# Seven products in the down product: the sums of weights formed a pair ahead in two buffers, six raw slots, products emptied at once, norm rows loaded late

## What was changed

- `RAW_SLOTS` goes from 4 to 6. The loads of the start are still issued in fours (`FIRST_LOADS`).
- `mixed` becomes two buffers of two tiles each. They lie in `scratch`, where the two norm rows are; the pairs of tiles use them in turn.
- `mix_weights` of a pair is done before the low half of the unit that stands four units ahead of the pair's first: the first pair's before U12, the second's before S0, the third's before S4, the fourth's before S8.
- In `take_seven`, on ScalarE and VectorE, a finished product is added (or copied) before `freed` of its unit, not after it. The split of the last up job's token sums moves from after unit 1 of the seven to after unit 3, that of the others from after unit 1 of the next up job to after unit 2.
- SyncE loads the rows `mlp_post` and `norm_a` in the last super-step: the first after the low half of its S15, with the tiles of D0 to D3 issued before it, the second after the tile of D7. VectorE waits for GpSimd's last scaled row before the super-steps begin.
- Before the up product the fifth unit is begun early too, and VectorE scales two pieces of the second half instead of one. Its splits of the turned pieces 2 and 3 of the first half come after one more low half.

```diff
-RAW_SLOTS = 4
+RAW_SLOTS = 6
+FIRST_LOADS = 4
-BEGUN = {"up": ((0, 1, 2), (3,)), "pool": ((0, 4, 1, 2), (3,))}
+BEGUN = {"up": ((0, 1, 2), (3, 4)), "pool": ((0, 4, 1, 2), (3,))}
...
-        mixed = sb("mixed_weights", [P, 2, UNIT])
...
+        mixed = scratch[:, 0:4 * UNIT].rearrange("p (b a n) -> p b a n", b=2, a=2)
...
                 if job in seven:
+                    if r not in mix_buffer:
+                        mix_buffer[r] = len(mix_buffer) % 2
+                        mix_ahead_of[n - len(PAIR_ORDER)] = r
...
-            loads(RAW_SLOTS - 1)
+            loads(FIRST_LOADS - 1)
...
-            e.wait_ge(*taken.at((proj[-1].id, 1)))
-            load_row(0, "mlp_post", t["mlp_post_gain"][0])
-            e.wait_ge(*row_gained.at(("up", 1, 3)))
-            load_row(1, "norm_a", t["norm_a_2"][0])
             through(up[1][-1])
...
+            loads(seven[-1].last + 4)
+            e.wait_ge(*low_done.at(seven[-1].last))
+            load_row(0, "mlp_post", t["mlp_post_gain"][0])
+            loads(down[-1][-1].last)
+            load_row(1, "norm_a", t["norm_a_2"][0])
...
-                    by_pool = name == "up" and (half, c) != (1, 0)
+                    by_pool = name == "up" and (half == 0 or c > 1)
...
             def units_after_up(s, c, job):
                 for n in range(job.at, job.last + 1):
                     freed(n)
-                    if n == job.at + 1:
+                    if n == job.at + 2:
                         split_sums(s, c)
...
             def take_seven(s):
                 job = seven[s]
                 for n in range(job.at, job.last + 1):
-                    freed(n)
-                    if n == job.at + 1:
-                        split_sums(s, len(up[s]) - 1)
                     for part in parts_ended_by(job, n) if s else ():
...
+                    freed(n)
+                    if n == job.at + 3:
+                        split_sums(s, len(up[s]) - 1)
...
                     kind, r = units[n]
-                    if r + 1 in read_from and read_from[r] == read_from[r + 1] == n:
+                    if n in mix_ahead_of:
                         e.wait_ge(*low_done.at(n - 1))
-                        mix_weights(r)
+                        mix_weights(mix_ahead_of[n])
...
-                if half == 1 and c == 0:
+                if half == 1 and c < 2:
...
             lows(after + 6)
+            e.wait_ge(*row_gained.at(("up", 1, 3)))
...
-                    for c in range(half, len(PIECES)):
+                    for c in range(2 * half, len(PIECES)):
```

More of the change, by code:

```diff
@@ L323, in build @@
         units, raws, read_until, read_from = [], [], {}, {}
+        mix_ahead_of, mix_buffer = {}, {}
         in_bank = [None] * 6
@@ L451, in source_of @@
                 return raw[:, (r + 1) % RAW_SLOTS, WIDE:]
-            return mixed[:, 0 if kind == OUTER else 1, :]
+            return mixed[:, mix_buffer[r], 0 if kind == OUTER else 1, :]
         def part_of(job):
@@ L520, in sync @@
                 e.dma_start(dst, src).then_inc(*vectors_ready.inc("vectors", by=16))
-            loads(SPLIT_SLOTS + RAW_SLOTS - 2)
+            loads(SPLIT_SLOTS + FIRST_LOADS - 2)
             through(begun[-1])
@@ L1040, in scalar @@
                 if n > 0:
-                    highs(min(n, RAW_SLOTS - 1))
+                    highs(min(n, FIRST_LOADS - 1))
             squares_of_x(1, slice(0, 4))
@@ L1479, in mix_weights @@
                 lower_left, lower_right = raw[:, a, WIDE:], raw[:, b, WIDE:]
-                outer = mixed[:, 0, :].rearrange("p (a n) -> p a n", a=2)
-                inner = mixed[:, 1, :].rearrange("p (a n) -> p a n", a=2)
+                outer = mixed[:, mix_buffer[r], 0, :].rearrange("p (a n) -> p a n", a=2)
+                inner = mixed[:, mix_buffer[r], 1, :].rearrange("p (a n) -> p a n", a=2)
                 e.wait_ge(*raw_ready[a].at(r))
@@ L1567, in vector @@
             for n, _ in enumerate(turned("mix", 0, "a", 1)):
-                lows(min(n, RAW_SLOTS - 1))
+                lows(min(n, FIRST_LOADS - 1))
             mean_squares("mix", 1, ("mix", 1, 3))
             scale_rows("mix", 1, 0, "mix_pre")
-            lows(RAW_SLOTS)
+            lows(FIRST_LOADS)
             run_all(turned("mix", 1, "a", 0))
@@ L1772, in vector @@
             lows(after)
-            for c in range(len(PIECES)):
-                turned_piece("up", 0, c)
+            turned_piece("up", 0, 0)
+            turned_piece("up", 0, 1)
             lows(after + 1)
+            turned_piece("up", 0, 2)
+            turned_piece("up", 0, 3)
             post_norm(1)
```

## The computation

```
# first block: a gated convolution mixer, then the MLP
o = einsum("bse,ed->bsd", mixed, w_out)            # 2048 x 2048
h = h + rms_norm(o, mix_post_gain)
m = rms_norm(h, mlp_pre_gain)
z = square(relu(einsum("bsd,df->bsf", m, w_up)))   # 2048 x 8192
z = einsum("bsf,fd->bsd", z, w_down)               # 8192 x 2048
h = h + rms_norm(z, mlp_post_gain)
# second block: a pooling layer (w_in_a, w_grp_a, w_out_a) behind
# rmsnorm(h, norm_a), then dilated window attention (w_k, w_v, w_in_b, w_out_b)
```

## The kernel as it stood

| | before |
|---|---|
| median of three runs | 2121.94 us |
| the profiled execution | 2121.56 us |
| its span, first to last instruction | 2119.5 us |
| mean granted clock of TensorE | 0.979 of full |
| TensorE busy with matmuls | 2021.8 us, 95% |
| VectorE | 1568.7 us, 74% |
| ScalarE | 1085.1 us, 51% |
| GpSimd | 114.7 us, 5% |
| the queue of the loads | 56.2% of 16 engines |

### Its profile

How to read it: one execution, slowest core, us unless ns; L and a number is a source line. 1 busy time by engine, 2 the same in 40 slices (tenths; PEclk the granted TensorE clock), 3 DMA queues, 4 the chain that set the end, 5 groups by cost and what they waited for, 6 DMA issues and landing times.

```text
span 2119.5 us, 28539 instructions
## 1 busy us (share of the span) xinstructions
PE 2021.8 (95%) x11261; PEld 1755.9 (83%) x11261; DVE 1568.7 (74%) x1951; ACT 1085.1 (51%) x1485; POOL 114.7 (5%) x152
## 2 busy tenths in 40 slices
PE   8999999798989898989898999999999999999998
PEld 7999988686868686868777888888888888888887
DVE  6999867858677776767688776548467788888764
ACT  6666564554444444444455555537444444545543
POOL 0000003111111020202020000000000000000000
PEclk9999999999999998999999999999999999999999
DMA  7655565564655545464634766556666555455673
GB/s 263 191 179 179 176 232 162 188 207 163 184 162 156 188 150 188 131 207 130 210 118 135 223 190 212 191 172 228 205 186 187 152 175 167 145 166 161 194 251 110
DMA packets 305639, 382.19 MB, mean 180 GB/s; under 512 B 11674, under 2 KB 237242, under 8 KB 303969
## 3 DMA queue, kind: packets, MB, share of 16 engines
q1 hardware_dynamic: 305360, 380.30, 56.2%
q10 hardware_dynamic: 144, 0.07, 0.0%
HBM read 376.12 MB, written 4.19 MB: 179 GB/s over the span
## 4 chain that ended last, share of the span: by engine, by line
PE 83%; DVE 8%; DMA 3%; issue 2%; ACT 2%; SPq 0%; POOL 0%; ACTq 0%; POOLq 0%; DVEq 0%
PE job_banks L623 30%; PE job_banks L626 15%; PE job_banks L709 8%; PE job_banks L710 8%; PE job_banks L711 8%; DVE weights_low L1503 4%; PE job_banks L595 3%; PE job_banks L596 3%; PE job_banks L594 3%; DMA raw_weights<-in_w_down 3%; PE aux_banks L914 1%; ACT weights_high L985 1%; DVE mixed_weights L1484 1%; DVE mixed_weights L1487 1%; DVE mixed_weights L1490 1%
## 5 line engine op out<-in xcount | busy, mean ns | idle before, releaser
L1503 DVE TENSOR_TENSOR weights_low<-raw_weights,weights_high 128x1024 fp32r<-128x1024 f32 (+1 forms) x696 | 822.0, 1201 | 389.9 <-ACT weights_high L985 385.9
L985 ACT ACTIVATE weights_high<-raw_weights 128x1024 fp32r<-128x1024 f32 (+1 forms) x696 | 711.0, 1036 | 523.6 <-PE job_banks L626 178.5
L623 PE MATMUL job_banks<-act_a,weights_high 128*128 128x512 f32 (+1 forms) x1992 | 589.6, 381 | 2.8 <-DVE act_a L1527 2.4
L626 PEld LDWEIGHTS job_banks<-act_a,weights_low 128*128 128x128 f32 x1880 | 348.2, 188 | 76.3
L626 PE MATMUL job_banks<-act_a,weights_low 128*128 128x256 f32 (+1 forms) x1880 | 368.6, 277 | 0.0
L623 PE MATMUL job_banks<-act_b,weights_high 128*128 128x512 f32 x1024 | 326.9, 400 | 0.0
L623 PEld LDWEIGHTS job_banks<-act_a,weights_high 128*128 128x128 f32 x1992 | 301.3, 189 | 4.6 <-issue 3.2
L709 PE MATMUL job_banks<-weights_high,act_b 128*128 128x512 f32 x480 | 194.7, 406 | 46.2 <-DVE wide_rows L1855 39.2
L626 PEld LDWEIGHTS job_banks<-act_b,weights_low 128*128 128x128 f32 x1024 | 192.3, 188 | 45.2
L626 PE MATMUL job_banks<-act_b,weights_low 128*128 128x256 f32 x1024 | 201.6, 278 | 0.0
L710 PE MATMUL job_banks<-weights_low,act_b 128*128 128x512 f32 x480 | 192.4, 401 | 0.0
(11 more groups left out here) (190 smaller groups left out, 2499.6 us busy)
## 6 DMA issues: line engine op xcount, KB each, us to landing
raw_weights<-in_w_up SPq DMA_DIRECT2D x128, 512.0 KB, 3.8
raw_weights<-in_w_down SPq DMA_DIRECT2D x128, 512.0 KB, 4.6
raw_weights<-in_w_in_b SPq DMA_DIRECT2D x128, 512.0 KB, 4.1
raw_weights<-in_w_in SPq DMA_DIRECT2D x80, 512.0 KB, 3.7
raw_weights<-in_w_in_a SPq DMA_DIRECT2D x64, 512.0 KB, 4.9
raw_weights<-in_w_out SPq DMA_DIRECT2D x32, 512.0 KB, 4.5
raw_weights<-in_w_out_a SPq DMA_DIRECT2D x32, 512.0 KB, 4.4
raw_weights<-in_w_v SPq DMA_DIRECT2D x32, 512.0 KB, 4.2
```

The lines of the kernel that those rows point to most:

```text
L623: made = e.matmul(o_both, wh[:, k, f * P:(f + 1) * P], rhs, start=opens, stop=False)
L626: made = e.matmul(o[:, 0, low_toks], wl[:, k, f * P:(f + 1) * P], x[:, first + kt, 0, low_toks], start=False, stop=kt == job.tiles - 1)
L985: e.activation(high[:, s, 0:width], source_of(n), ACT.Copy).then_inc(*high_done.inc(n))
L1503: e.tensor_tensor(low[:, s, 0:width], source_of(n), high[:, s, 0:width].bitcast(F32), ALU.subtract).then_inc(*low_done.inc(n))
```

## Expected

TensorE was taken as the bound, its waits ending in VectorE's order. Six middle super-steps 50.6, first 8.0, last 2.5 and small edits 0.4 sum to 61.5 us less: 2060 us (chance 0.60), range 2044 to 2080.

## Measured

The kernel now needs 3.5% less time.

| | before | after |
|---|---|---|
| median (range, runs) | 2122.17 us (2121.69 to 2126.13, 4) | 2048.56 us (2047.49 to 2049.45, 4) |
| span of the profiled execution | 2119.5 us | 2047.0 us |
| mean granted clock of TensorE | 0.979 | 0.994 |
| TensorE busy | 2021.8 us, 95% | 1993.6 us, 97% |

The ratio is 0.9649, with an interval from 0.9632 to 0.9666: 73.6 us less, where 2060 us (61.5 less) was forecast, with a range of 2044 to 2080.

A forecast was written before the change was run, and what follows sets the result against it.

The forecast's parts named there:

- The stop before S12: Seven products: with sums a pair ahead, TensorE's 3.18 us stall before S12 and its 2.9 us slow stretch are gone.
- The sums in the stage of U12 to U15: First pair's sums before U12: VectorE enters the next stage 1.3 us late and has recovered by S7.
- Rival A: Sums wait for raw tiles landing 1 to 2 us later; lateness returns at S3 and D0: 2070, up to 2080; chance 0.18.
- D0 at T+22.3: Down product: D0 starts 22.3 us after S0, formerly T+30.8 to 31.7; TensorE waits 3.1 us instead of 4.5 to 7.1.
- rival C: D2 or D3 still wait for a transfer, the stop before D0 stays 5 to 7 us: 2080 to 2085; chance 0.09.
- The slow stretch after each stop: Behind the remaining stop before D0 in each middle super-step: a lowered clock costs 2.5 us.
- rival B: The clock stays up after the remaining 3.1 us stop: 6 x 2.5 = 15 us less, 2045; chance 0.10.
- The first super-step: One wait of 7.9 us at S3, later stalls gone, D0 at 417.3 instead of 423.47: 8 us less (5 to 12).
- The last super-step: Norm's chain behind D7 ends 2.9 us earlier, TensorE waits some 5 us and runs slow after: 2.5 us less (0 to 8).
- Rival D: Each of four sets of sums waits 4.2 us for tiles, D0 8 us later than before: 64 us more, 2186; chance 0.03.

The follow-up runs named there:

- the late row: Changed kernel with the norm row mlp_post loaded after the tiles of D4 to D7 and not before them: 2045.37 us, ratio 0.964.
- the doubled matmuls: Changed kernel with the first two matmuls of the second up job done twice in seven super-steps: 2054.19 us, ratio 0.9677.
- all three alterations: Changed kernel with products emptied before the low halves of D0 and D2, first pair's sums two units ahead, mlp_post row after D4 to D7's tiles: 2024.37 us.

## Review

### Why the prediction was right, and where it was off

*The stop before S12.* Right: no wait for low halves is left, and the run with the sums at their own pair brings it back (26.8 us in 8).

*The sums in the stage of U12 to U15.* Right in mechanism and near in size: a wait of 1.05 us for the tile where an entry into the next stage 1.3 us late was worked out, and gone by S7. Rival A, by which it would not be recovered, did not come about.

*D0 at T+22.3.* Right: 22.23 in the third super-step, with a stop of 2.8 instead of 3.1 us and no idle in VectorE's order before it (rival C is out). Without slow stretches the sum gave 22.3 + 66.35 = 88.65 us for a super-step; 88.71 to 88.75 were measured.

*The slow stretch after each stop: the step that failed.* The prediction put 2.5 us behind each of the remaining stops, 6 x 2.5 = 15 us, on the seven stops of 3.14 to 3.18 us of before. Measured: one of the six, 90.21 - 88.73 = 1.5 us in all. That term was 13.5 us too large, and the six came out 13.0 shorter than forecast (533.9 against 546.9): it is the whole difference. It was rival B, given 0.10, whose time of 2045 lies 3.6 us under the measured one; the forecast range holds the result because it reached down to B. The profiles of all twelve kernels show what stands in place of the step. Of the stops of 3.1 to 3.6 us 32 of 34 have a lowered clock behind them, the two others (3.36 and 3.57 us) do not; all longer ones in and behind the super-steps have it. Of those of 2.7 to 3.0 us 10 of 30 have it: before D0 one of seven in after and with the late row, two of seven with the first sums two units ahead, five of seven with the doubled matmuls. So the outcome of seven stops of 3.14 us and more was carried to stops 0.3 us shorter, for which it is far less frequent, and B was given too little. A longer stop makes a slow stretch likelier; neither length decides it. The Trainium skill, "TensorE: Matmul & The Clock Gate", part 1, says that the full clock hangs on how busy the array has lately been; the equal stops with unequal outcomes here (2.81 and 2.80 us in one execution) fit it better than a price for each stop would. What exactly is looked at these runs don't show.

*The first super-step.* The total was near, 7.4 us against 8.0, and D0 came at 417.85 against 417.3, but not in the way described. One wait of 7.9 us at S3 was forecast; there were two, 3.54 at U12 (the second up job's bank, emptied by an engine already late) and 4.93 at S3, each with a lowered clock of 3.4 us behind it, where one slow stretch was forecast. VectorE waited 6.41 us for the first pair's tile, not 4:

```profile
370.74 1.22 DVE L1490 TENSOR_TENSOR scratch<-raw_weights 128x1024 f32<-128x1024 f32 x1 [6.41 <-DMA raw_weights<-in_w_down]
...
379.31 0.70 PE L629 MATMUL job_banks<-act_a,weights_high 128*128 128x512 f32 x2 [3.54 <-DVE value L1526]
...
400.59 0.77 PE L739 MATMUL job_banks<-weights_high,act_b 128*128 128x512 f32 x1 [4.93 <-DVE value L1526]
```

The landing of 4.2 us of the earlier trace rows was taken from another stretch; between 352 and 372 us of after the two tiles of down weights that were issued took 6.2. The late engine pays at the first bank it has to empty, and that is in the up jobs already. The sum held because S3 hangs on VectorE's emptying alone, whose end was forecast for 398.9 to 399.6 and came at 400.4, wherever TensorE had waited before.

*The last super-step.* 1.5 us against 2.5 and 0.4. The norm's chain did come forward, more than forecast: from S0, VectorE combines 31.11 us later instead of 35.40 (4.3 earlier, against 2.9) and scales the first rows 4.3 earlier too (48.09 instead of 52.38):

```profile
1049.18 0.68 DVE L1838 TENSOR_TENSOR wide_rows<-wide_rows,aux_banks 128x512 f32<-128x512 f32 x1
...
1066.16 2.74 DVE L1549 SCALAR_TENSOR_TENSOR wide_rows<-resid,rstd,scratch 128x512 f32<-128x512 f32 x4
...
1066.97:1073.50 6.53, 6.53 (x27) 5.84 (x28) 4.97 (x9) 5.02 (x9) 0.10 (x1) 0.55 0.23 71
```

But the wait that the prediction named with it (about 5 us) is 5.93, and the last row, the stretch behind it, has a clock of 0.55 over 6.53 us, 2.9 us lost. 4.3 less 2.9 leaves 1.4 of the 1.5. Here the clock took back most of what the chain gave. It was not priced in the forecast beyond a word.

*Slower.* Rival D is out: in super-steps 2 to 8 each first set waits 0.88 to 1.20 us for its tile, four second sets wait 0.21 to 0.60 us, and no other set waits.

### What to carry to other kernels

In a program of fixed order, look at what stands ahead of the instruction that frees a buffer: with eight units of lookahead the low halves of four later units stood before the emptying on which the next job waited, and moving it past them gave 21 us for no work saved. Buffers that remove no work (two more raw slots) can carry half of a gain, because they shorten the gaps in another engine's own order (here 33 us less waiting for tiles on ScalarE); take the parts back one by one to see it. And a stop's price has two terms, its own length and the clock behind it, of which the second may come or stay away for equal stops and is no constant: state both cases as forecasts with chances.

### What was not expected of the chip

A stop of 2.80 us left the granted clock at 1.00 in one super-step, and one of 2.81 us was followed by 0.58 in another, with the same work around it. In the kernel after, whose super-steps repeat at 88.74 us, the good outcome repeated six times in a row; with 0.46 us more in each super-step it became mixed (0.65, 1.00, 1.00, 0.71, 0.50 and so on), and the spread of the runs went from 2.0 to 6.7 us. Stops of 3.1 to 3.6 us mostly have the bad outcome (32 of 34 in all profiles), but one of 3.36 and one of 3.57 us have full clock behind them. Nor is a short stop safe: with all three alterations one of 2.06 us before U12 has the clock lowered 1 us after it (0.72 over 6.05 us), while one of 2.43 us in the kernel before has full clock behind it. The price of a lowered clock also varied: it lasted 3.4 us behind most stops of 3.1 us and 6.8 us behind one of 3.15 (0.72 over the 12 us around it).
